# Gating, pooling and turned rows between the attention's units of a two-layer hybrid decoder; heads rounded where they are summed

## The diff under test

Gating (three pieces), pooling (five pieces, each with means, linear part and evacuation in successive units) and the turning of `u` (two pieces) become pieces between the attention's units. `cat` is no longer one buffer: blocks 4 to 7 have places of their own, blocks 0 to 3 (the heads) are rounded and split from the buffer `pj` in which they were summed. Rounding and splitting are pieces too, except for block 3. The mixer contracts `k` in the order 4, 5, 6, 7, 1, 0, 2, 3. The pooling's linear part takes 512 columns at a time instead of two times 272, with the sample's columns in a piece of their own, and the PSUM banks used are 6 and 7. The two weight buffers are given back after the pieces `slc_values` 1 and 3 instead of after the units, and the first mixer weight block is rounded at unit 56.

```diff
+          gating_0=12, gating_1=12, gating_2=14, gate_take_0=13, gate_take_1=15, gate_take_2=16,
+          pool_0=32, pool_1=33, pool_2=36, pool_3=37, pool_4=46, turn_u_0=50, turn_u_1=51,
+          round_1=53, round_sample=61, round_weights=56)
...
+ORDER = (4, 5, 6, 7, 1, 0, 2, 3)
...
-        cat = R[:, :].rearrange("p (k t) -> p k t", k=KD)
+        cat = {4: Z[:, 2048:2048 + T], 5: Z[:, 2048 + T:2048 + 2 * T], 6: Z[:, 0:T], 7: Z[:, 1088:1088 + T]}
+        cat_s = pj[:, NT, 0:4 * NS].rearrange("p (g t) -> p g t", g=4)
...
 # TensorE
             def win_scores(l):
+                pe.wait_ge(gm_done, at(l, 3, 3))
...
             def slc_values(l, n):
...
+                if h == 1:
+                    pe.drain().then_inc(wi_done, 1)
...
             def turn_outputs(l):
+                pe.wait_ge(ct_done, at(l, 2, 2))
...
-            def give_back(l):
-                pe.wait_ge(sm_dve, step(l, DVE_STEPS, "outputs_taken"))
-                pe.wait_ge(o_freed, at(l, 16, 16))
-                pe.drain().then_inc(wi_done, 2)
...
+            def gating(l, n):
+                if n == 0:
+                    pe.wait_ge(gv_ready, at(l, 1, 1))
+                    pe.wait_ge(sk_freed, at(l, 8, 8 + 2))
+                if n == 2:
+                    pe.wait_ge(gm_done, at(l, 3, 1))
...
+            def pool_linear(l, n):
+                bank = 6 + n % 2
+                pe.wait_ge(pd_done, at(l, 5, n + 1))
...
+                    last = mm(PS[0:HD, bank, :], pw[:, n - 1, :], pooled[:, (n - 1) % 2, :], True, True)
...
             def mixer_out(l):
-                        for k in range(KD):
+                        for i, k in enumerate(ORDER):
                             if n == 0 and q == 0:
-                                pe.wait_ge(cat_split, at(l, KD, k + 1))
+                                pe.wait_ge(cat_split, at(l, NSPL, i + 1 + (i >= 4)))
...
                 prompt_attention(l, pieces)
-                give_back(l)
-                gating(l)
-                pooling(l)
-                turn_rows(l)
                 mixer_out(l)
...
 # ScalarE
+            def round_output(l, g):
+                act.wait_ge(o_freed, at(l, 16, 4 * (NT - 1) + g + 1))
+                af(xs[:, 0, g, 0:TP].rearrange("p (t n) -> p t n", t=NT), pj[:, 0:NT, g * P:(g + 1) * P],
+                   ACT.Copy).then_inc(cat_rounded, 1)
...
+                also(pieces, AT["round_weights"], lambda: round_wm(l, 0))
...
                 prompt_attention(l, pieces)
-                pooling(l)
+                round_output(l, 3)
+                round_wm(l, 1)
                 mixer_out(l)
...
 # VectorE
+                for i, u in enumerate((57, 58, 60, 61)):
+                    also(pieces, u, lambda i=i: low_cat(l, 4 + i))
+                also(pieces, 63, lambda: low_sample(l))
+                for u, g in ((64, 1), (65, 0), (66, 2)):
+                    also(pieces, u, lambda g=g: low_output(l, g))
                 prompt_attention(l, pieces)
-                gather_outputs(l)
-                gating(l)
-                pooling(l)
-                turn_rows(l)
-                for k in range(KD):
-                    dve.wait_ge(cat_rounded, at(l, KD, k + 1))
-                    tt(xs[:, 1, k, :], cat[:, k, :], xs[:, 0, k, :].bitcast(F32), ALU.subtract).then_inc(cat_split, 1)
+                low_output(l, 3)
                 add_y(l, 1)
```

More of the change, by code:

```diff
@@ L47 @@
           slc_rows_1=22, slc_exp_1=23, slc_turn_0=27, slc_values_0=34, slc_values_1=39, slc_turn_1=41,
-          slc_values_2=48, slc_values_3=55, slc_take=56, turn_outputs=58, take_outputs=59)
+          slc_values_2=48, slc_values_3=55, slc_take=56, turn_outputs=58, take_outputs=59,
+          gating_0=12, gating_1=12, gating_2=14, gate_take_0=13, gate_take_1=15, gate_take_2=16,
+          pool_0=32, pool_1=33, pool_2=36, pool_3=37, pool_4=46, turn_u_0=50, turn_u_1=51,
+          round_1=53, round_sample=61, round_weights=56)
 PE_STEPS = ("cmp_scores", "cmp_turned", "cmp_outputs", "importance", "selection", "win_scores", "win_turned", "win_values",
@@ L57 @@
 TO_ACT_STEPS = ("cp_scores", "cmp_maxima", "win_maxima", "slc_maxima_0", "slc_maxima_1")
+ORDER = (4, 5, 6, 7, 1, 0, 2, 3)
+NSPL = KD + 1
 CP_STEPS = [(0, 1), (1, 1), (0, 0), (2, 1), (1, 0), (3, 1), (2, 0), (3, 0)]
@@ L113, in step, with also @@
     return at(l, len(steps), steps.index(name) + 1)
+def also(pieces, u, piece):
+    first = pieces.get(u)
+    pieces[u] = (lambda: (first(), piece())) if first else piece
 def build(nc, x_in, wi, wo, cmp_t, slc_k, slc_v, win_k, win_v, win_rows, hist_rows, table, par, consts, tri,
@@ L155, in build @@
         wi_lo = over("wi_lo", [P, 2, 16, P], FR, offset=at_wi)
-        wm_hi = over("wm_hi", [P, 2, 16, P], FR, offset=at_wo)
         wi_first = over("wi_first", [P, 16, P], FR, offset=at_m + 4 * (XS - KF * P))
@@ L222, in build @@
         grs = sm[:, 184:189]
-        pooled = Z[:, 0:2 * T].rearrange("p (a t) -> p a t", a=2)
+        cat = {4: Z[:, 2048:2048 + T], 5: Z[:, 2048 + T:2048 + 2 * T], 6: Z[:, 0:T], 7: Z[:, 1088:1088 + T]}
+        cat_s = pj[:, NT, 0:4 * NS].rearrange("p (g t) -> p g t", g=4)
+        pooled = WOF[0:HD, 3584:3584 + 2 * TP].rearrange("p (a t) -> p a t", a=2)
+        pooled_s = WOF[0:HD, 3584 + 2 * TP:3584 + 2 * TP + 4 * NS].rearrange("p (g t) -> p g t", g=4)
+        gate_tmp = WOF[:, 3584:3584 + 512].rearrange("p (a n) -> p a n", a=2)
         pad = Z[:, 0:P - NS]
@@ L507, in _ @@
                     nc.gpsimd.tensor_tensor(wi_lo[:, n % 2, :, :], WI[:, n % 2, :, :],
-                                            wm_hi[:, n % 2, :, :].bitcast(F32), ALU.subtract).then_inc(wm_split, 1)
+                                            wi_hi[:, n % 2, :, :].bitcast(F32), ALU.subtract).then_inc(wm_split, 1)
                 low_wo(at(l, NWR, NCH + 1), 0)
@@ L940, in slc_turn @@
                 pe.wait_ge(sm_act, step(l, ACT_STEPS, "slc_columns_%d" % (n - 2) if n >= 2 else "win_columns"))
+                if n in (4, 5):
+                    pe.wait_ge(pl_done, at(l, 5, 4))
                 own(pe)
@@ L1069, in prompt_attention @@
                         pieces[u]()
-            def gating(l):
-                pe.wait_ge(gv_ready, at(l, 1, 1))
-                for t in range(5):
+            def gating(l, n):
[4 more added lines that the diff above has]
+                    pe.wait_ge(gm_done, at(l, 3, 1))
+                own(pe)
+                for t in ((0, 1), (2, 3), (4,))[n]:
                     r = ROWS[t]
@@ L1076, in gating @@
                     for hh in range(4):
[L1077 to L1092, removed]
+                        o = t % 2 * 256 + hh * HD
@@ new lines, in gating, with pool_means @@
+                        last = mm(PS[0:r, 6 + n % 2, o:o + HD], w[:, hh, :],
+                                  pj[0:r, t, C_V + hh * HD:C_V + (hh + 1) * HD], t % 2 == 0 and hh == 0, True)
+                last.then_inc(gm_ready, 1)
+            def pool_means(l, n):
+                bank = 6 + n % 2
+                if n == 0:
+                    pe.wait_ge(sm_act, step(l, ACT_STEPS, "slc_columns_3"))
+                elif n == 4:
+                    pe.wait_ge(sm_act, step(l, ACT_STEPS, "slc_columns_7"))
+                elif n >= 2:
+                    pe.wait_ge(pl_done, at(l, 5, n - 1))
+                own(pe)
+                if n == 0:
+                    bandh = cst("bandh", 120).rearrange("p (g t) -> p g t", g=4)
+                    bandn = cst("bandn", NS).rearrange("p (g t) -> p g t", g=4)
+                    for g in range(4):
+                        out = PS[0:HD, bank, g * NS:(g + 1) * NS]
+                        mm(out, pj[0:NS, NT, C_P + g * HD:C_P + (g + 1) * HD], bandn[:, g, :], True, False)
+                        mm(out, prm("hist", 120)[:, g * HD:(g + 1) * HD], bandh[:, g, :], False, True)
+                    for k in range(2):
+                        c0 = C_U + k * P
+                        last = nc.tensor.transpose(PS[:, bank, 4 * NS + k * NS:5 * NS + k * NS], pj[0:NS, NT, c0:c0 + P],
+                                                   ident[0:NS, 0:NS])
+                else:
+                    g = n - 1
+                    band = cst("band").rearrange("p (g t) -> p g t", g=4)
+                    band0 = cst("band0").rearrange("p (g t) -> p g t", g=4)
+                    c0 = C_P + g * HD
@@ L1099, in means @@
                             mm(PS[0:HD, bank, t * P:(t + 1) * P], z, band[:, g, 0:P], False, False)
[L1100 to L1104, removed]
@@ L1106, in pooling @@
-                pw = prm("pw", HD).rearrange("p (g e) -> p g e", g=4)
[L1107 to L1113, removed]
-                    own(pe)
[L1115 to L1127, removed]
+                            last = mm(PS[0:HD, bank, t * P:t * P + 15], pj[:, t - 1, c0:c0 + HD], band[:, g, P:P + 15],
+                                      False, t == NT - 1)
@@ new lines, in pool_means @@
+                last.then_inc(pd_ready, 1)
```

(150 more changed lines are left out.)

## What the kernel has to compute

```python
def _gmlp(u, v, ws, bias):                       # 4 heads x 64, chunks of 128
    s = einsum('hts,bnshd->bnthd', tril(ws), vc) + bias
    return u * s.reshape(B, n, GM_W)

def _pool(z_ext, pos0, pw, ps):                  # trailing windows 2, 4, 8, 16
    for g, w in enumerate(POOL_WINDOWS):
        d = window_sum(g, w) / cnt - cur[..., sl]
        outs.append(einsum('btc,ce->bte', d, pw[g]))
    return concatenate(outs, -1) * ps

def _mixer(...):
    ...
    o_nsa  = _gate_merge(gates, o_c, o_s, o_w)   # attention heads, 512 wide
    o_gm   = _gmlp(gu, gv, ws, gb)               # 256 wide
    o_pool = _pool(z_ext, 0, pw, ps)             # 256 wide
    y = concatenate([o_nsa, o_gm, o_pool], -1) @ w_o
```

## The kernel as it stood

| | |
|---|---|
| median of 3 executions | 2740.72 us (2735.7 to 2741.63) |
| profiled execution, its own time | 2744.07 us |
| its span in the trace | 2742.3 us, 47362 instructions |
| TensorE busy | 2564.1 us (94%), granted clock 0.938 in the mean |
| VectorE busy | 1024.1 us (37%) |
| ScalarE busy | 700.2 us (26%) |
| GpSimd busy | 326.4 us (12%) |
| chain that ended last | TensorE 79%, VectorE 7%, issue 5%, ScalarE 2% |

### Its profile

The page is one execution under the profiler, slowest core; times in us unless marked ns, Lnnn a source line. Parts: engine busy times, 40 slices in busy tenths (PEclk is TensorE's granted clock), DMA queues, the critical chain, the costliest instruction groups (busy, mean ns, idle before and its releaser), DMA issues.

```text
span 2742.3 us, 47362 instructions
## 1 busy us (share of the span) xinstructions
PE 2564.1 (94%) x17900; PEld 2320.5 (85%) x17900; DVE 1024.1 (37%) x1888; ACT 700.2 (26%) x1107; POOL 326.4 (12%) x323
## 2 busy tenths in 40 slices
PE   8999999998887899999999999999988878999997
PEld 8999888797455889999999997888964558999997
DVE  2222121526564552233442221116356636422424
ACT  3121010322352342223332211004124523321312
POOL 0000000033232200002100000000342312000031
PEclk9999999997786899999999999999978869999999
DMA  4322343122522112231223224331134312122222
GB/s 154 128 83 92 119 136 123 43 85 87 186 75 81 59 65 93 78 117 64 99 87 119 92 84 139 127 104 64 64 120 158 91 59 77 62 92 84 95 85 75
DMA packets 110028, 263.75 MB, mean 96 GB/s; under 512 B 15379, under 2 KB 85170, under 8 KB 91314
## 3 DMA queue, kind: packets, MB, share of 16 engines
q1 hardware_dynamic: 99810, 231.12, 24.6%
q0 software_dynamic: 10080, 30.73, 3.5%
HBM read 256.06 MB, written 14.24 MB: 99 GB/s over the span
## 4 chain that ended last, share of the span: by engine, by line
PE 79%; DVE 7%; issue 5%; SPq 3%; ACT 2%; POOLq 1%; PEld 1%; DVEq 1%; DMA 1%; POOL 0%; PEldq 0%; ACTq 0%
PE PS L520 77%; PEld PS L520 1%; SPq L335 1%; DVEq L1573 1%; POOLq L448 1%; DVE x L1728 1%; DVE xs L1718 1%; SPq L346 1%; DVE Z L1576 1%; SPq L331 1%; PE PS L1042 1%; DVE x L1576 0%; DVE Z L1923 0%; DVE Z L1724 0%; POOLq L452 0%
## 5 line engine op out<-in xcount | busy, mean ns | idle before, releaser
L520 PE MATMUL PS<-xs,wi_hi 128*128 128x272 f32 x5376 | 1012.0, 288 | 2.5 <-DVE wi_lo L1576 2.5
L520 PE MATMUL PS<-xs,wi_lo 128*128 128x272 f32 x2944 | 854.9, 290 | 0.0
L520 PEld LDWEIGHTS PS<-xs,wi_hi 128*128 128x128 f32 x5376 | 843.7, 188 | 2.9 <-issue 2.9
L520 PEld LDWEIGHTS PS<-xs,wi_lo 128*128 128x128 f32 x2944 | 559.4, 190 | 0.0
L1576 DVE TENSOR_TENSOR wi_lo<-WI,wi_hi 128x2048 fp32r<-128x2048 f32 x80 | 183.4, 2292 | 402.4 <-ACT wi_hi L1210 402.4
L520 PE MATMUL PS<-H,WO 128*128 128x272 f32 x1408 | 327.5, 394 | 1.5
L520 PEld LDWEIGHTS PS<-H,WO 128*128 128x128 f32 x1408 | 266.1, 190 | 60.9 <-issue 7.0
L1210 ACT ACTIVATE wi_hi<-WI 128x2048 fp32r<-128x2048 f32 x80 | 153.3, 1916 | 319.2 <-DMA WI<-wi_dram 319.2
L439 POOL TENSOR_TENSOR wo_lo<-WO,wo_hi 128x2816 fp32r<-128x2816 f32 x20 | 125.8, 6288 | 805.0 <-ACT wo_hi L1210 805.0
L520 PE MATMUL PS<-wo_hi,xs 128*128 128x352 f32 x768 | 194.1, 330 | 13.6 <-DVE xs L1718 8.3
L520 PE MATMUL PS<-h_hi,wo_lo 128*128 128x272 f32 x704 | 202.7, 288 | 0.0
(11 more groups left out here) (220 smaller groups left out, 3014.6 us busy)
## 6 DMA issues: line engine op xcount, KB each, us to landing
WI<-wi_dram SPq DMA_DIRECT2D x94, 1024.0 KB, 4.7
WO<-wo_dram SPq DMA_DIRECT2D x42, 1408.0 KB, 6.0
M<-cmp_t_dram SPq DMA_DIRECT2D x256, 128.0 KB, 2.3
M<-slc_k_dram SPq DMA_DIRECT2D x128, 64.0 KB, 2.2
M<-slc_k_dram POOLq DMA_DIRECT2D x128, 64.0 KB, 2.3
M<-slc_v_dram SPq DMA_DIRECT2D x128, 64.0 KB, 2.1
M<-slc_v_dram POOLq DMA_DIRECT2D x128, 64.0 KB, 2.3
o_win_s_dram<-win_rows_dram POOLq DMA_DIRECT2D x2, 4064.0 KB, 3.8
```

Source lines behind the costliest of these rows:

```text
L520: return nc.tensor.matmul(out, lhsT, rhs, start=start, stop=stop, skip_group_check=True)
```

## Forecast, written ahead of the run

Only program order was taken to bound the kernel where the change acts. Per layer, 35 us go and 12 return (20 less 8 less 4, plus 4): 23 us gained, 46 in all, giving 2695 us, range 2676 to 2717.

## On the chip

The edit saved 1.2% of the run time.

The changed kernel takes 2701.28 us in the median (2693.71 to 2714.24, 4 runs) beside 2738.21 us for the kernel before on the same chip: a ratio of 0.9875, 95% interval 0.9829 to 0.9921, or 36.9 us less. The time lies inside the range that was given (2676 to 2717 us), 6 us above the forecast of 2695 us.

The account below looks back on a forecast made before the run.

Parts of the forecast that it names:

- 35.1 us per layer go: Between the last attention matmul and the mixer's first product: this stretch leaves the path, 70 us for two layers.
- The work costs TensorE 20 us between the units, 31.9 us at the attention's clock: Inside the attention: the moved 31.9 us at clock 0.50 become 20 us per layer at mean clock 0.81.
- About 8 us fall into the wait for the sample's values: Between two attention pieces: about 8 of the 20 us fall where TensorE waits 8.4 us for `slc_v` anyway.
- 4 us vanish in other idle time, 4 us are added by rounding and splitting: In the units: TensorE's further idle time absorbs 4 us; rounding and splitting on ScalarE and VectorE add 4 us.
- Net 12 us back, 23 us gained per layer, 46 us in all: Per layer, 35 us go and 12 us return inside the attention: 23 us gained, 46 us in all, giving 2695 us.
- The way to the other side: In the attention: nothing absorbed, half clock kept, 7 us more than the stretch returns, 2755 us; held unlikely, slower 0.04.

Follow-up runs that it names:

- first trace: The profiled execution of the changed kernel in the first comparison with the kernel before: 2693.71 us, in a median of 2701.28 us.
- second execution: The changed kernel run again with no edit, as base of the follow-up experiments: 2708.12 us, ratio 0.9897 to the kernel before.

## Afterwards

### Why the prediction was right, and what it sized wrongly

The main cause is the one forecast: behind the attention's 64 units, which the engines walk in order, lay 35.1 us per layer in which TensorE did gating, pooling and turning one after the other at half clock while the mixer waited, and the change takes this stretch off the path. After the change the mixer's first product starts where the attention's last matmul ends (880.18 and 880.24 us). With this work moved back behind the units, and the heads' rounding and splitting and the early return of the weight buffers kept, the stretch returned with 34.6 us and the kernel took 2750.80 us, 11.2 us more than the kernel before and 42.7 us more than the changed one. So these other parts of the change earn nothing by themselves. Whether the gap would close without them was not tried.

Step by step:

- *35.1 us per layer go.* Right, in both layers.
- *The work costs TensorE 20 us between the units, 31.9 us at the attention's clock.* About right, but it has two prices. TensorE's busy time in the units of layer 0 rose by 14.4 us in one execution (from 123.72 to 138.15 us) and by 21.2 us in another (to 144.87 us). The gating's first two pieces alone took 3.79 us at a granted clock of 0.95 and 7.09 us at 0.50. Of six passes traced (two layers each of two executions of the changed kernel and one with GpSimd's subtraction cut up), three took 13.0 to 13.3 us from unit 12 to 14, around this gating, and three 18.1 us.
- *About 8 us fall into the wait for the sample's values* (the load of `slc_v`). Right in size: this wait shrank from 8.4 to 0.4 us. With the work left out altogether it grew to 12.9 us, and of the 16 to 23 us by which the units were then ahead 10 to 14 were lost again at this load. But the prediction took the load's end as given, and it was not: the load's buffers are given back by units 17 to 39, and with gating and pooling ahead of these its last transfer was issued at 142.7 us after the first unit in one execution and 149.7 us in another, where it was 136.8 us before.
- *4 us vanish in other idle time, 4 us are added by rounding and splitting.* The first was not measured by itself. The second was too small: the last units (56 to 62) became 6.0 us longer, from 7.8 to 13.8 us. About 3 us of this is a stall that the prediction did not see: GpSimd's 4.50 us subtraction for the mixer's first weight block now runs beside these units, and VectorE's scaling of the softmax weights, 0.35 us elsewhere, took 3.88 us beside it. With the subtraction cut into eight instructions it took 0.78 us, and the step from unit 58 to 60 2.6 us instead of 5.7 us.
- *Net 12 us back, 23 us gained per layer, 46 us in all.* The first trace shows 22.9 and 25.4 us, a second execution 14.2 and 21.4 us. The medians give 36.9 us in the first comparison (2738.21 to 2701.28 us) and 31.5 us in the second (2739.62 to 2708.12 us), that is 18.5 and 15.8 us per layer. The first comparison's interval, 21.6 to 46.8 us, still holds 46 us; the second's, 20.8 to 35.6 us, does not. The mis-sized term is what comes back: 35.1 - 18.5 = 16.6 us and 35.1 - 15.8 = 19.3 us instead of 12 us. Two parts of it are shown: 5 us per layer where the gating runs at half clock, and 3 us per layer for the stall beside GpSimd. That the first trace came within 3 us per layer of the forecast is in part luck: the stall was not foreseen, and the gating ran at the higher clock in both layers.
- *The way to the other side, 31.9 us and half of VectorE's and ScalarE's work back per layer, 2755 us.* It fell: the kernel took 2701.28 us, and leaving the work out wins only 22.9 us in both layers together.

What is not shown: why TensorE's clock rose ahead of the gating in one execution and only behind it in another, after the same 4.11 us of standing still; and whether the weight load that now starts before the last sample values have landed makes these later. With the work moved back behind the units the load of the sample's values began at the same place as in the kernel before (52.9 and 53.0 us after the first unit of layer 0), and the products that wait for its end began at 141.9 instead of 139.0 us. That fits, but other parts of the change were in that kernel too, and the weight load was not tried alone.

### What to carry to other kernels

A serial stretch on a busy engine is worth moving when another stretch of the same engine holds waits, such as one for a load: what is placed ahead of that wait can fill it, up to its length; what goes beyond that, and what is placed behind it, is paid. Look up what the load itself waits for, since its end is not fixed: here work ahead of the units that give back its buffers made it later by 6 us (last transfer issued at 142.7 instead of 136.8 us). Price the moved work from its busy time at both clocks, as it may run at either in its new place. And look at what the neighbours do there: the GpSimd instruction that was harmless where VectorE only copied from PSUM beside it (0.68 us in the kernel before, as elsewhere) stopped a short VectorE instruction on SBUF in the middle of a chain (3.88 us instead of 0.35 us).

### What the runs showed of the hardware

- In the kernel before, TensorE was busy for 31.94 of the 35 us behind the attention's units, and its granted clock stayed at 0.50, the lower of its two levels (1.2 GHz), from end to end. In the second execution of the changed kernel 8 us around the gating, busy throughout, stayed at 0.50 as well. The Trainium skill, page "TensorE: Matmul & The Clock Gate", part 1, says that the throttled state is the default and that activity releases it. In these two stretches the clock was not released while TensorE worked.
- A VectorE tensor_scalar on SBUF, started 0.7 us after a GpSimd tensor_tensor of 4.50 us had begun, ended 0.08 us after it (3.88 us instead of 0.35 us). Cut into eight, the GpSimd work took 6.08 us instead of 4.50 us, and the VectorE instruction waited 0.43 us instead of 3.53 us. The Trainium skill, page "SBUF — State Buffer", section "Who interferes with whom", states it so: the two share a port pair, whoever issues first has it for the whole instruction while the other is blocked, and tensor_scalar is among the instructions that can contend for it, in the modes in which it uses both ports. The trace agrees that the second was blocked until the first ended; in which mode the instruction ran, no run here shows.
- The same 32 matmuls of the same program took 3.79 us in one execution (granted clock 0.95) and 7.09 us in another (0.50), and the step from unit 12 to 14 around them 13.0 and 18.1 us: work that is put where the clock differs from execution to execution has no single price.
